# Reordering the output projection, the router steps and one rotary transpose in a hybrid retention, attention and expert layer

**Profiler page.** One profiled execution on the slowest core, in us unless ns is written; L12 is line 12 of the kernel. 1 busy time (PEld: TensorE's weight loads), 2 busy tenths in 40 slices (PEclk: granted clock), 3 DMA queues, 4 the chain that ended last, 5 costly groups with the idle time before them and its releaser, 6 DMA issues.

```text
span 1477.3 us, 18817 instructions
## 1 busy us (share of the span) xinstructions
PE 1424.8 (96%) x6950; PEld 783.0 (53%) x6950; DVE 498.5 (34%) x971; ACT 367.0 (25%) x726; POOL 65.4 (4%) x43
## 2 busy tenths in 40 slices
PE   5799999999999999999999999999999999999996
PEld 3588777877778763444444444444443443344332
DVE  3645635555577732211211211221121122112212
ACT  4554755424544321101101100110110110001100
POOL 0050032003000000000000000000000000000000
PEclk9899999999999999999999999999999999999999
DMA  9812311244668989999999999999999999999996
GB/s 357 304 57 104 124 48 68 107 169 167 216 232 293 354 348 390 422 421 421 422 422 422 422 421 422 422 422 421 422 422 422 422 422 422 421 421 422 421 421 279
DMA packets 94768, 491.79 MB, mean 333 GB/s; under 512 B 9536, under 2 KB 10176, under 8 KB 43488
## 3 DMA queue, kind: packets, MB, share of 16 engines
q1 hardware_dynamic: 94720, 491.15, 82.1%
HBM read 490.07 MB, written 1.05 MB: 332 GB/s over the span
## 4 chain that ended last, share of the span: by engine, by line
PE 76%; SPq 11%; DMA 8%; DVE 2%; issue 2%; ACT 1%; DVEq 0%; ACTq 0%
PE bank L1712 22%; PE bank L1723 11%; SPq L612 10%; PE bank L1432 8%; PE bank L1433 8%; PE bank L1434 8%; PE bank L1702 6%; DMA wx<-in_w_exp_in 6%; PE bank L1752 3%; DMA wx<-in_w_exp_out 2%; PE bank L1610 2%; PE bank L1734 2%; PE bank L1515 2%; PE bank L1586 1%; PE bank L1598 1%
## 5 line engine op out<-in xcount | busy, mean ns | idle before, releaser
L1712 PE MATMUL bank<-wx,xg 128*64 128x512 f32 x2048 | 471.8, 599 | 10.1 <-DMA wx<-in_w_exp_in 7.3
L1712 PEld LDWEIGHTS bank<-wx,xg 128*64 128x64 f32 x2048 | 138.3, 137 | 286.7 <-issue 268.8
L1723 PE MATMUL bank<-wx,act_t 128*64 128x512 f32 x1024 | 232.5, 596 | 1.1 <-DMA wx<-in_w_exp_out 1.1
L1432 PE MATMUL bank<-wh,hH 128*128 128x512 f32 x416 | 174.1, 418 | 6.2 <-DVE hL L980 6.2
L876 ACT ACTIVATE a_sb<-bank 128x512 f32<-128x512 f32 x32 | 19.1, 597 | 636.7 <-PE bank L1712 636.7
L1433 PE MATMUL bank<-wl,hH 128*128 128x512 f32 x416 | 164.5, 396 | 0.0
L1434 PE MATMUL bank<-wh,hL 128*128 128x512 f32 x416 | 164.5, 395 | 0.0
L1723 PEld LDWEIGHTS bank<-wx,act_t 128*64 128x64 f32 x1024 | 70.5, 137 | 133.7 <-issue 125.0
L1341 DVE COPY a_sb<-bank 128x512 f32<-128x512 f32 x32 | 22.1, 691 | 340.8 <-PE bank L1712 340.8
L903 DVE TENSOR_TENSOR wl<-raw,wh 128x2048 fp32r<-128x2048 f32 x54 | 122.7, 2307 | 40.9 <-ACT wh L642 40.9
L1702 PEld LDWEIGHTS bank<-onehot,u 128*128 128x128 f32 x992 | 113.1, 192 | 25.4 <-issue 25.4
(11 more groups left out here) (228 smaller groups left out, 1140.4 us busy)
## 6 DMA issues: line engine op xcount, KB each, us to landing
wx<-in_w_exp_in SPq DMA_DIRECT2D x256, 1024.0 KB, 25.9
wx<-in_w_exp_out SPq DMA_DIRECT2D x128, 1024.0 KB, 26.2
raw<-in_w_in SPq DMA_DIRECT2D x38, 1024.0 KB, 7.5
raw<-in_w_ada SPq DMA_DIRECT2D x16, 1024.0 KB, 5.0
raw<-in_w_ada SPq DMA_DIRECT2D x16, 512.0 KB, 11.3
raw<-in_w_ret_o SPq DMA_DIRECT2D x8, 1024.0 KB, 8.3
raw<-in_w_attn_o SPq DMA_DIRECT2D x4, 1024.0 KB, 8.3
raw<-in_w_out SPq DMA_DIRECT2D x4, 1024.0 KB, 7.5
```

What stands on the lines that cost most here:

```text
L1432: pe.matmul(ps[:], hi, wh[wslot][:, kk, :], start=start, stop=False)
L1712: last = pe.matmul(banks[4 + c][half * HALF:(half + 1) * HALF, :], xg[:, k, :], wx[slot_of(m)][:, half * FF + c * CW:half * FF + (c + 1) * ...
L1723: last = pe.matmul(banks[6][half * HALF:(half + 1) * HALF, :], act_t[:, 2 * c + s, :], wx[slot_of(m)][:, s * D + half * CW:s * D + (half + ...
```

**Starting point.**

| what | before |
|---|---|
| time, median of 3 runs | 1483.51 us (1476.19 to 1484.56) |
| the profiled execution, its own time | 1479.2 us |
| its span | 1477.3 us |
| TensorE busy | 1424.8 us (96%) |
| VectorE busy | 498.5 us (34%) |
| ScalarE busy | 367.0 us (25%) |
| GpSimd busy | 65.4 us (4%) |
| read from memory | 490.07 MB, 332 GB/s over the span |

**Computes.**

```python
mod = silu(c) @ w_ada + b_ada            # 6 rows: sh1, sc1, g1, sh2, sc2, g2
h  = rms_norm(x, norm1) * (1 + sc1) + sh1          # hc: the same for ctx, with c_ctx
qr, kr, vr, gr, qa, ka, va, gate_r, gate_a = split_in_proj(h @ w_in)     # hc likewise
q_r, k_r = apply_rope(qr), apply_rope(kr) * k_scale
o_r = bidir_retention(q_r, k_r, vr, ..., states from the context)        # 4 heads
q_a, k_a = apply_rope(rms_norm(qa, g)), apply_rope(rms_norm(ka, g))
o_a = block_attention(q_a, concat(k_ac, k_a), concat(v_ac, v_a))         # 8 heads, 2 of keys
y = sigmoid(gate_r) * ((silu(gr) * rms_norm(o_r)) @ w_ret_o) + sigmoid(gate_a) * (o_a @ w_attn_o)
x = x + g1 * (y @ w_out)
t = rms_norm(x, norm2) * (1 + sc2) + sh2
logits = t @ w_router + b_router          # 32 experts, the 4 best, softmax over them
x = x + g2 * sum_e comb[:, e] * (swiglu(t @ w1[e] + b1[e]) @ w2[e] + b2[e])
```

**Modification.** Seven edits. (1) The output projection takes both tiles of the first chunk of columns and then both of the second, where it took both chunks of the first tokens first; all four transposes of y come ahead of it. (2) The router's transposes of the first columns go into the third output tile, and the last transpose, the logits and the rank of the first tokens go between blocks 4, 5 and 7 of the last output tile. (3) Rows 2 and 3 of the modulation sums (the shift of norm 2) are no longer summed over partitions and broadcast by TensorE; the shift column is made by eight products with a column of ones straight from the sums. (4) The transpose of the second rotary result of attention comes one tile later. (5) ScalarE modulates the context's rows after the second opened tile, where it did after the fourth. (6) The second half of the first chunk's weights is loaded ahead of the last block of the second scale tile, and both engines split it before they wait for that tile. (7) The bank numbers skip two, and the ring of early slots changes its order.

```diff
@@ -61,7 +61,7 @@
 def units():
 
     out = [("scale", 0, 0), ("scale", 0, 1), ("scale", 0, 2), ("half", 0), ("scale", 0, 3), ("half", 2)]
-    out += [("scale", 1, k) for k in range(4)] + [("half", 1), ("half", 3)]
+    out += [("scale", 1, k) for k in range(3)] + [("half", 1), ("scale", 1, 3), ("half", 3)]
     gates = [(g, k) for g in range(2) for k in range(KB)]
     behind = {("vr", 2): 2, ("gr", 2): 1, ("vr", 3): 2, ("gr", 3): 1, ("gate_r", 0): 1, ("gate_r", 1): 1,
               ("gate_a", 0): 1, ("gate_a", 1): 1, ("ret_o", 0): 1, ("ret_o", 1): 1, ("ret_o", 2): 1, ("ret_o", 3): 1,
@@ -78,7 +78,7 @@
 UNITS = units()
 NPRE = len(UNITS)
 UNIT_AT = {u: n for n, u in enumerate(UNITS)}
-RING_START, RING = (0, 1, 2, 3, 4, 5, 6, 7, 0, 1, 2, 4), (6, 7, 0, 1, 3, 2, 5, 4)
+RING_START, RING = (0, 1, 2, 3, 4, 5, 6, 7, 0, 1, 2, 4), (6, 7, 0, 2, 3, 1, 5, 4)
 UNIT_SLOT = [RING_START[n] if n < 12 else RING[(n - 12) % 8] for n in range(NPRE)]
 UNIT_USE = [UNIT_SLOT[:n].count(s) for n, s in enumerate(UNIT_SLOT)]
 TRANSFERS = [2 if u[0] == "scale" else 1 for u in UNITS]
@@ -121,7 +121,8 @@
             for t in TILES_OF[kind]:
                 slots.append((kind, c, t))
                 if kind in ("qa", "ka", "qr", "kr"):
-                    after.setdefault(s + 2, []).append((("rT", kind, c, t), "act"))
+                    wait = 3 if (kind, c, t) == ("qa", 0, 3) else 2
+                    after.setdefault(s + wait, []).append((("rT", kind, c, t), "act"))
                 s += 1
 
     def at(n, name, who):
@@ -137,7 +138,7 @@
         if u % 2:
             at(n + 3, ("av", u // 2), "dve")
 
-    for j in range(4):
+    for j in range(2):
         at(slots.index(("gate_a", 1, 3)), ("ada", j), "act")
     for h in range(RH):
         v_end, g_end = slots.index(("vr", h, 1)), slots.index(("gr", h, 3))
@@ -158,15 +159,16 @@
     plan += [(("attn_o", 0, 2), "dve"), (("shT",), "act"), (("attn_o", 0, 3), "dve"), (("shift", 0), "dve")]
     plan += [(("attn_o", 1, 2), "dve"), (("shift", 1), "dve"), (("yT", 0, 0), "dve"), (("yT", 1, 0), "dve")]
     plan += [(("attn_o", 1, 3), "dve"), (("yT", 0, 1), "dve"), (("ada", 4), "act"), (("ada", 5), "act")]
-    plan += [(("out", 0, 2), "dve"), (("yT", 1, 1), "dve"), (("out", 1, 2), "dve")]
-    plan += [(("uT", 0, 0), "act"), (("uT", 0, 1), "act"), (("out", 0, 3), "dve"), (("logits", 0), "dve")]
-    plan += [(("uT", 1, 0), "act"), (("rank", 0), "dve"), (("out", 1, 3), "dve")]
+    plan += [(("yT", 1, 1), "dve"), (("out", 0, 2), "dve"), (("out", 0, 3), "dve")]
+    plan += [(("uT", 0, 0), "act"), (("uT", 1, 0), "act"), (("out", 1, 2), "dve")]
+    plan += [(("uT", 0, 1), "act"), (("logits", 0), "dve"), (("rank", 0), "dve"), (("out", 1, 3), "dve")]
     plan += [(("uT", 1, 1), "act"), (("logits", 1), "dve"), (("ada", 6), "act"), (("rank", 1), "dve"), (("ada", 7), "act")]
     return plan
 
 
 
-BETWEEN = {("out", 0, 3): [("uT", 0, 0), ("uT", 0, 1)], ("out", 1, 3): [("uT", 1, 0), ("rank", 0)]}
+BETWEEN = {("out", 1, 2): {4: [("uT", 0, 0), ("uT", 1, 0)]},
+           ("out", 1, 3): {4: [("uT", 0, 1)], 5: [("logits", 0)], 7: [("rank", 0)]}}
 
 PLAN = psum_plan()
 OPEN = [("proj", "qa", 0, 2), ("proj", "qa", 0, 3), ("proj", "qr", 0, 2), ("proj", "qr", 0, 3)]
@@ -182,6 +184,8 @@
         if name in first:
             out.append(first[name])
         else:
+            if name == ("b1", 0):
+                ring += 2
             out.append(ring % 8)
             ring += 1
     return out
@@ -692,8 +696,7 @@
                     done(act.activation(xT[:, 2 * j:2 * j + 2, at_:at_ + 256],
                                         bank_of(name)[:].rearrange("p (a b) -> p a b", b=256), ACT.Copy))
                 elif kind == "scale":
-                    if name[1] == 0:
-                        split_high(0)
+                    split_high(name[1])
                     full(act, name)
                     done(act.activation(mod1[:, name[1], :], bank_of(name)[:], ACT.Copy))
                 elif kind == "ada":
@@ -709,7 +712,6 @@
                                        ACT.Square, accum_out=stat[:, 4 + t:5 + t]).then_inc(squares, 1)
                     std(4, 2)
                 elif name == ("cols", 1):
-                    split_high(1)
                     high_rows(1)
                     split_high(3)
                 elif kind == "proj":
@@ -732,6 +734,12 @@
                             part = bank_of(name)[:, j * AD:(j + 1) * AD]
                             ins = act.activation(part, part, ACT.Square, accum_out=stat[:, 8 + j:9 + j])
                         done(ins)
+                        if name == OPEN[1]:
+                            was_read(act, ("cT", 2))
+                            was_read(act, ("cT", 3))
+                            for k in range(KB):
+                                act.activation(xT[:, k, 0:CTX], xT[:, k, 0:CTX], ACT.Identity, scale=scale1[:, k, 1:2],
+                                               bias=shift1[:, k, 1:2]).then_inc(hc_full, 1)
                         std(8, heads)
                     elif w == "vr":
                         full(act, name)
@@ -814,12 +822,6 @@
                                         bank_of(name)[:].rearrange("p (a b) -> p a b", b=P), ACT.Copy))
 
                 if name == OPEN[3]:
-
-                    was_read(act, ("cT", 2))
-                    was_read(act, ("cT", 3))
-                    for k in range(KB):
-                        act.activation(xT[:, k, 0:CTX], xT[:, k, 0:CTX], ACT.Identity, scale=scale1[:, k, 1:2],
-                                       bias=shift1[:, k, 1:2]).then_inc(hc_full, 1)
                     for k in range(KB):
                         act.wait_ge(hc_full, k + 1)
                         act.activation(hH[:, k, 0:CTX], xT[:, k, 0:CTX], ACT.Copy).then_inc(hc_rounded, 1)
...
...
@@ -1052,8 +1054,7 @@
 
                     h = name[1]
                     ks = slice(4 * h, 4 * h + 4)
-                    if h == 0:
-                        split_low(0)
+                    split_low(h)
                     full(dve, name)
                     m = bank_of(name)[:, 0:16].rearrange("p (k c s) -> p k c s", c=2, s=2)
 
@@ -1073,7 +1074,6 @@
                         dve.wait_ge(squares, 4)
                         norm_rows(4, 0)
                     else:
-                        split_low(1)
                         low_rows(1)
                         split_low(3)
                 elif kind == "proj":
@@ -1190,13 +1190,13 @@
                     t -= 2
                     cols = slice(col * CW, (col + 1) * CW)
                     if (col, t) == (0, 0):
-                        was_read(dve, ("ada", 3))
+                        was_read(dve, ("ada", 1))
                         dve.wait_ge(in_x1, 16)
                     full(dve, name)
                     done(dve.tensor_tensor(u2[:, t, cols], bank_of(name)[:], mod_row(0)[:, cols], ALU.mult))
                     was_read(dve, name)
                     dve.tensor_tensor(x1[:, t, cols], x1[:, t, cols], u2[:, t, cols], ALU.add).then_inc(x1_ready, 1)
-                    dve.wait_ge(x1_ready, 2 * t + col + 1)
+                    dve.wait_ge(x1_ready, 2 * col + t + 1)
                     dve.tensor_tensor(u2[:, t, cols], x1[:, t, cols], mod_row(2)[:, cols], ALU.mult).then_inc(u_ready, 1)
                     if col:
                         rsqrt(10 + 4 * t, 1, D, lambda: mean2(t))
@@ -1433,12 +1433,11 @@
                 pe.matmul(ps[:], hi, wl[lslot][:, kk, :], start=False, stop=False)
                 return pe.matmul(ps[:], lo, wh[wslot][:, kk, :], start=False, stop=stop)
 
-            def product(ps, hi, lo, n, cols, k0=0, start=True, stop=True, blocks_of=None, between=()):
+            def product(ps, hi, lo, n, cols, k0=0, start=True, stop=True, blocks_of=None, between={}):
 
                 for k in range(KB):
-                    if k == 4:
-                        for other in between:
-                            router_tile(other)
+                    for other in between.get(k, ()):
+                        router_tile(other)
                     if k % 4 == 0:
                         halves(2 * n + k // 4)
                     if blocks_of is not None and (k0 + k) % blocks_of[2] == 0:
@@ -1451,7 +1450,7 @@
 
                 if name[0] == "uT":
                     _, t, j = name
-                    pe.wait_ge(u_ready, 2 * t + j + 1)
+                    pe.wait_ge(u_ready, 2 * j + t + 1)
                     tile(name, lambda ps: turn(ps, [u2[:, t, (4 * j + k) * P:(4 * j + k + 1) * P] for k in range(4)]))
                 elif name[0] == "logits":
                     t = name[1]
@@ -1648,8 +1647,14 @@
                     pe.wait_ge(y_ready, 2 * j + t + 1)
                     tile(name, lambda ps: turn(ps, [gate_r[:, t, (4 * j + k) * P:(4 * j + k + 1) * P] for k in range(4)]))
                 elif kind == "shT":
-                    was_read(pe, ("ada", 3))
```

(26 more changed lines are left out.)

**Outcome.** Change in run time: -0.45%.

The changed kernel takes 1471.07 us (median of 22 runs, 1469.54 to 1479.9), the kernel before 1477.13 us over 22 runs (1475.16 to 1485.26): 6.06 us less, ratio 0.9955 with a 95% interval of [0.994, 0.997].

What follows compares the result with a forecast made beforehand. TensorE's progress before about 590 us and fully busy DMA engines from 600 us were taken to set the expert stage's pace; 4.6 + 1.7 - 0.3 = 6.0 us off 1483.5 gave 1477.5 us, range 1470 to 1483.

Steps and rivals of the forecast that it cites:

- What TensorE reaches earlier ahead of 590 us moves the end by as much: Expert stage: DMA engines are full from 600 us; work TensorE reaches before about 590 us shifts the end equally.
- The earlier slots of the output order bring nothing: Output projection: weight slots freed earlier by the new order only fill the ring sooner; given no gain.
- The opening keeps 4.6 us because GpSimd's context work then holds TensorE near 80.5 us: Opening: 5.14 us wait shrinks; GpSimd's 10.16 us of context work ends near 80.5, against 85.16 before; 4.6 us kept.
- Starting GpSimd's work on the context some 3 us earlier belongs to the gain: Opening: GpSimd starts the context's low halves some 3 us earlier than 73.30, ending near 80.5 us.
- Two broadcasts less give 1.7 us and the column products cost what the transposes did: Modulation: two broadcast matmuls of 1.72 us fall away; eight column products cost about what eight transposes did.
- The router steps in the last tile cost some 0.3 us: Output projection: routing of the first tokens squeezed into the last tile may cost some tenths; 0.3 us in the sum.
- The new order of the opening's loads gives nothing: Opening: its second half stays on the same chain; no term in the sum.

**Why the prediction was right on the gain and in part wrong on what made it.**

The forecast was a gain of 6.0 us; measured were 6.06 us (1477.13 to 1471.07 us, medians of 22 runs). The absolute figure, 1477.5 us, was 6.4 us too high, and the measured time lies only 1 us inside the lower end of the range: the forecast started from 1483.5 us, the median of three runs, and over 22 the kernel before is itself at 1477.13. That the sum came out within 0.1 us is in part luck: 4.6 stood for 4.4 by another mechanism, and 1.7 less 0.3 for 1.5.

Main cause: TensorE reaches the experts 5.91 us earlier (539.26 to 533.35 us in the profiled executions), and behind them the stream of expert weights moves with it. In this pair of profiles 4.4 us of it were won in the opening and 1.5 us at the shift column (the column of norm 2's shift). Of the 4.4 us about half is clock and not waiting. The means over runs split the gain otherwise, as said below, and how it divides between the two places is not settled.

- **What TensorE reaches earlier ahead of 590 us moves the end by as much: right.** From the request for the third expert's first block to the end it is 1477.3 - 583.75 = 893.6 us before and 1468.4 - 576.19 = 892.2 after, and between 891.9 and 894.2 in six kernels with parts of the change, while the request itself moved between 576 and 587 us.
- **The earlier slots of the output order bring nothing: right as far as the runs can tell.** With the output order alone the transfers rose from 137 to 384 GB/s between 515 and 525 us, and from the second shift step to the experts TensorE took 45.00 us for 45.06. In runs whose mean clock was 0.989 or more it took 0.8 +- 1.2 us less than before, and the change without it (median 1471.87 us) 0.9 +- 1.1 us more than the whole change. Both hold zero; a gain near 1 us is not excluded.
- **The opening keeps 4.6 us because GpSimd's context work then holds TensorE near 80.5 us: the total was nearly right (4.4), this step was wrong.** GpSimd started 3.47 us earlier, took 9.05 us instead of 10.16 and finished at 78.88 us, before TensorE needed it at 80.76. What held TensorE were three waits on VectorE's rotary work, 0.17, 1.86 and 0.86 us, of which the forecast had only the middle one, at 1.3. Against the old wait of 5.14 us that is 2.25 us less waiting. The other 2.15 us were not in the sum as a term: before, the granted clock fell to 0.5 (1.2 GHz) at about 69 us, inside the wait, and the products behind it ran 0.43 us apart instead of 0.23 until 75.6 us; in the changed kernel's profile it did not fall behind the short waits. With the rotary and context edits alone it did fall, and this part of the opening shortened by 1.9 us instead of 4.4. The Trainium skill, "TensorE: Matmul & The Clock Gate", section "What's actually happening", says that the array runs at 1.2 or 2.4 GHz and that activity is what lifts the lower one; its section "Wait — 56ns, not 53.3ns?" has products of 512 columns start 426.7 ns apart at the lower clock and 215.7 ns at the higher. The trace agrees at the lower clock with 430 ns, and shows some 230 ns at the higher, a little more than the page.
- **Starting GpSimd's work on the context some 3 us earlier belongs to the gain: right.** It started at 69.83 us for 73.30. With the rotary transpose alone the context tile waited 3.47 us for GpSimd, started at 83.35 us, and the kernel took 1478.51 us for 1477.31.
- **Two broadcasts less give 1.7 us and the column products cost what the transposes did: the sum nearly right, the second half wrong.** The eight products take 1.68 us where the transposes took 0.58. It was made up by the wait behind them, which fell from 1.17 to 0.33 us: 1.72 - 1.10 + 0.84 = 1.46 us, and the gain between the context tile and the experts is 5.91 - 4.40 = 1.51. That wait ends when the router's bias has landed, the last of four small transfers (issued at 482.71 us and 5.1 us under way before, while TensorE went on at 487.90). It is no fixed length: with the rotary and context edits alone it grew to 2.08 us and took back 0.9 of the 1.45 us that had come through to the shift column.
- **The router steps in the last tile cost some 0.3 us: mis-sized, they cost nothing.** From the second shift step to the experts it is 45.06 us before and 45.01 after.
- **Not forecast: how often the clock falls for long.** With the second rotary transpose in its old place 36 of 91 runs had a mean clock under 0.989 (18 of 55 of the kernel before, 18 of 36 of three others), with it one tile later 5 of 53; the lower group is mostly 7 to 9 us slower. In the one profile of a run at 0.987 or less, that of the change without the rotary and context edits, 17 us at half clock in the experts' second round made 8.5 us. Comparing only runs with a clock of 0.989 or more, the change gains 6.3 us, the rotary and context edits alone 1.9 +- 0.8, the shift column alone 3.0 +- 0.9, and the change without the rotary and context edits 5.0 +- 0.7. So in such runs these two edits are worth 1.3 to 1.9 us and not 4.4, and the shift column alone gains as much or more. Why they go with fewer long falls isn't settled: the counts show it, no run isolates it.
- **The new order of the opening's loads gives nothing (the opening's second half stays on the same chain): not tested alone.** In the profiles before and after, the first rotary transpose starts at the same 61.58 us. By the means, what the change without the rotary and context edits gained beyond the shift column and the output order is 5.0 - 3.0 - 0.8 = 1.2 us, with about 1.6 us of uncertainty either way.

Open as well: the shift column alone gained twice the 1.5 us that its rows account for. In its profile a fall of the clock near 430 us is missing that costs the kernel before 1.7 us, but the full change's profile has such a fall at 424 us.

**What to carry to other kernels.**

In this kernel a wait of TensorE cost its own length and, where the clock fell behind it, what the lower clock added to the products that followed, so a saving should be read from row to row in the trace, clock included, and not from the idle time alone. One profile of each kernel does not divide a gain of a few microseconds: set the means of runs with like clock beside it. Taking one wait away shows the next one in line: look at every engine and every small transfer that must deliver for the following tiles, and move its work too, or the gain ends there. Where weights stream through a full ring that still waits for TensorE later, freeing slots sooner brought nothing that these runs could tell from zero; compare the last stretch with spare transfer time.

**What the runs showed of the hardware that was not expected.**

- The granted clock fell with TensorE busy throughout. At 430 us before, it was half for 3.4 us right after 5.6 us of plain float32 broadcasts and 32 by 32 transposes; with half the broadcasts it fell at 424 us in the whole change's profile and not at all in that of the shift column alone. In the kernel without the rotary and context edits it was half for 17 us from 570 us on, beginning in eight bias products of 32 rows.
- The same program lands in groups. The kernel before ran at a mean clock of 0.989 to 0.993 and 1477.3 us, or at 0.985 to 0.987 and 1484.4 us. The Trainium skill, "TensorE: Matmul & The Clock Gate", section "What's actually happening", says that the point at which the clock rises differs between runs of one kernel. In the profiles here falls differ too, and the one long fall that was profiled cost 8.5 us, about the 8.7 between the two groups of that kernel. Three runs were not enough to place the kernel before: their median was 6 us above that of 22.
